# A hybrid diffusion trunk on eight cores: the order of the opening loads, the modulation in pairs, and u accumulated row by row

**Trace summary.** One profiled execution on the slowest core, in us unless ns is written; L12 is line 12 of the kernel. 1 busy time (PEld: TensorE's weight loads), 2 busy tenths in 40 slices (PEclk: granted clock), 3 DMA queues, 4 the chain that ended last, 5 costly groups with the idle time before them and its releaser, 6 DMA issues.

```text
span 2565.7 us, 39737 instructions; the slowest of 8 cores (2555.5 to 2565.7 us)
## 1 busy us (share of the span) xinstructions
PE 2193.6 (85%) x14474; PEld 1245.0 (49%) x14474; DVE 1415.1 (55%) x2310; ACT 713.6 (28%) x1257; POOL 156.2 (6%) x206
## 2 busy tenths in 40 slices
PE   0226999999999177999996999999999999999994
PEld 0113555555555155455553555555555555555552
DVE  3754488889888277455346555555555554111114
ACT  1213234334433177433115222222222221000001
POOL 0000000000000190000000000000000000000000
PEclk9977999999999599999998999999999999999997
DMA  9994688888889860777961333332333325433334
GB/s 170 219 204 125 151 185 188 179 187 186 181 195 182 202 147 2 193 182 199 256 165 47 66 66 66 56 60 52 64 66 66 66 48 155 98 68 57 63 63 174
DMA packets 112925, 327.17 MB, mean 128 GB/s; under 512 B 20960, under 2 KB 73568, under 8 KB 94944
## 3 DMA queue, kind: packets, MB, share of 16 engines
q0 software_dynamic: 26064, 169.95, 38.4%
q1 hardware_dynamic: 86672, 154.68, 19.2%
HBM read 427.54 MB, written 66.98 MB: 193 GB/s over the span
## 4 chain that ended last, share of the span: by engine, by line
PE 73%; DVE 15%; DMA 5%; issue 4%; ACT 1%; another core or an unknown queue 1%; DVEq 1%; SPq 0%; ACTq 0%
PE psum L1659 29%; PE psum L1742 15%; PE psum L712 10%; PE psum L1451 7%; PE psum L768 3%; PE psum L1472 2%; PE psum L1476 2%; DMA aux<-sg_T 1%; DMA Qq<-qk_T 1%; DMA mmask_f<-mmask 1%; PE psum L1343 1%; DVE x L1797 1%; DVE pre_t L534 1%; DVE x L1624 1%
## 5 line engine op out<-in xcount | busy, mean ns | idle before, releaser
L1659 PE MATMUL psum<-xm,wbuf 128*128 128x512 bf16 (+1 forms) x4128 | 746.0, 344 | 4.7 <-DVE accA L1698 4.7
L1659 PEld LDWEIGHTS psum<-xm,wbuf 128*128 128x128 bf16 x4128 | 404.3, 98 | 346.5 <-issue 7.4
L712 PE MATMUL psum<-xm,wbuf 128*128 128x480 bf16 (+1 forms) x2112 | 408.6, 350 | 2.6 <-ACT stage L735 2.5
L1742 PE MATMUL psum<-act,wd 128*128 128x480 bf16 (+1 forms) x2112 | 380.9, 344 | 0.0
L712 PEld LDWEIGHTS psum<-xm,wbuf 128*128 128x128 bf16 x2112 | 206.1, 99 | 176.7 <-issue 19.3
L1742 PEld LDWEIGHTS psum<-act,wd 128*128 128x128 bf16 x2112 | 206.7, 98 | 174.0
L1547 DVE SCALAR_TENSOR_TENSOR x<-psum,modv,x 128x384 f32<-128x384 f32 (+1 forms) x192 | 75.6, 435 | 348.6 <-PE psum L1742 266.1
L1674 ACT ACTIVATE accB<-psum,convb_f,convw_f 128x1280 f32<-128x1280 f32 x44 | 62.4, 1418 | 310.3 <-PE psum L1659 310.3
L735 ACT ACTIVATE stage<-psum 128x480 f32<-128x480 f32 x132 | 69.3, 525 | 276.1 <-PE psum L712 263.5
L1451 PE MATMUL psum<-msrc,wbuf 128*128 128x480 bf16 (+1 forms) x768 | 138.6, 344 | 2.1 <-DVE msrc L1577 2.1
L1674 ACT ACTIVATE accA<-psum,convb_f,convw_f 128x1280 f32<-128x1280 f32 x44 | 62.4, 1418 | 265.7 <-PE psum L1659 263.6
(11 more groups left out here) (260 smaller groups left out, 2804.8 us busy)
## 6 DMA issues: line engine op xcount, KB each, us to landing
wbuf<-wmod POOLq DMA_DIRECT2D x48, 1024.0 KB, 13.3
wbuf<-wupa POOLq DMA_DIRECT2D x22, 1024.0 KB, 8.0
wbuf<-wupb POOLq DMA_DIRECT2D x22, 1024.0 KB, 8.0
wd<-wdown POOLq DMA_DIRECT2D x32, 704.0 KB, 6.3
sg_T<-stage SPq DMA_DIRECT2D x64, 240.0 KB, 7.5
aux<-sg_T SPq DMA_DIRECT2D x64, 240.0 KB, 3.8
x_t<-xT SPq DMA_DIRECT2D x4, 2560.0 KB, 67.7
x<-xT SPq DMA_DIRECT2D x16, 640.0 KB, 32.3
```

What stands on the lines that cost most here:

```text
L712: mm = e.matmul(ps[:, :n_], lhsT=wv[:, k, mi * 128:(mi + 1) * 128], rhs=xm3[:, k, t0:t0 + n_], start=(k == 0), stop=(k == 15))
L1659: mm = e.matmul(psum[:, base + t0:base + t0 + n], lhsT=wv[w][:, k, mi * 128:(mi + 1) * 128], rhs=xm2v[:, k, t0:t0 + n], start=(k == 0), st ...
L1742: mm = e.matmul(banks[ti][:, :n], lhsT=wv[:, k, :], rhs=act3[:, half * 22 + k, t0:t0 + n], start=(half == 0 and k == 0), stop=(half == 1 a ...
```

**Old kernel.**

| | before |
|---|---|
| time, median of 3 | 2582.64 us (2565.36 to 2864.64) |
| profiled execution, its time and its span | 2567.23 us, 2565.7 us |
| spans of the 8 cores | 2555.5 to 2565.7 us |
| mean granted clock of TensorE, by core | 0.942 to 0.956 |
| PE, DVE, ACT busy | 85%, 55%, 28% |
| first u matmul of the unbroken run; first projection of round 0 | 221.93 us; 292.69 us |
| `wmod` matmuls of the opening | 30.7 to 161.5 us |
| DVE busy in 150 to 170 us; DMA share there | 0.94 us of 20; 1.02 |

**Task.**

```python
def layer_forward(x, mod, p, h0_re, h0_im, rope, ctx_kv):
    sh1, sc1, g1, sh2, sc2, g2 = mod            # silu(cond) @ w_mod + b_mod, split in six
    xm = rmsnorm(x, p['norm_mix_g']) * (1.0 + sc1) + sh1
    out, k, v, h_re, h_im = mixer(xm, p, h0_re, h0_im, rope, ctx_kv)
    x = x + g1 * out
    xm2 = rmsnorm(x, p['norm_ffn_g']) * (1.0 + sc2) + sh2
    x = x + g2 * conv_ffn(xm2, p)
    return x, k, v, h_re, h_im

def mixer(...):
    u, q, k, v, g_s, g_a = split(xm @ p['w_in'])
    y_ssm, h_re, h_im = ssm_branch(u, p, h0_re, h0_im)      # scans of both directions
    ...

def ssm_discretize(lam_re, lam_im, log_dt, b_re, b_im):
    lam_bar = exp(lam * exp(log_dt))
    b_bar = ((lam_bar - 1.0) / lam)[..., None] * bmat
```

**Modification.** The token loads come before the weights (POOL waits for the third token block before it issues any weight). The `wmod` blocks come in pairs of a shift block and its scale block (0 and 8, 1 and 9, ...) through three of the buffers, with u's first block in the fourth. A pair's modulation is evicted by ACT, completed by DVE and applied to rows 2p and 2p + 1. PE accumulates all six parts of u's first two tiles at once, row by row, in six PSUM banks. The reciprocal square root of the norm moves from DVE and ACT (square root, reciprocal) to ACT (Ln, Exp). B is no longer in the slabs: it comes with C, and its factor goes into the powers. Each direction has a slab buffer of its own, and both are stored after the last `wmod` blocks have landed.

```diff
-    worder = [("wmod", b) for b in range(16)] + [("wu", b) for b in range(4)]
+    worder = [("wmod", b) for p in range(8) for b in (p, 8 + p)]
+    worder.insert(8, ("wu", 0))
+    worder += [("wu", b) for b in range(1, 4)]
...
+    wslot, wprev, last = {}, {}, {}
+    for i, w in enumerate(worder):
+        wslot[w] = i % NS if i >= 17 else 3 if w[0] == "wu" else (i - (i > 8)) % 3
+        wprev[w] = last.get(wslot[w])
+        last[wslot[w]] = w
...
-            if i >= NS:
-                e.wait_ge(*at("pe_lin", ("w",) + worder[i - NS]))
-            e.dma_start(out=wbuf[i % NS][:, :n], in_=din[nm][b].rearrange("p k n -> p (k n)")).then_inc(
-                *done("w%d" % (i % NS), (nm, b), by=16))
+            if wprev[nm, b]:
+                e.wait_ge(*at("pe_lin", ("w",) + wprev[nm, b]))
+            e.dma_start(out=wbuf[wslot[nm, b]][:, :n], in_=din[nm][b].rearrange("p k n -> p (k n)")).then_inc(
+                *done(wsem(nm, b), (nm, b), by=16))
...
+    CONST0 = (("ssmp", ssmp_t), ("cond", cond_f), ("sgn", sgn), ("bmod", bmod), ("gvec", gvec), ("psw", psw_f), ("mmask", mmask))
...
-            if bi == 1:
-                e.dma_start(out=ssmb_t, in_=din["ssmb"][0].rearrange("p a n -> p (a n)")).then_inc(*done("ld_b", 0, by=16))
+        for b in (14, 7, 15):
+            e.wait_ge(*at(wsem("wmod", b), ("wmod", b)))
         for d in range(2):
             e.wait_ge(*at("pre_dve", (d, "end")))
-            e.dma_start(out=slab_T[d].rearrange("q p n -> p q n"), in_=PS3).then_inc(*done("st_slab", d, by=16))
-            if d == 0:
-                e.dma_start(out=ssmb_t, in_=din["ssmb"][1].rearrange("p a n -> p (a n)")).then_inc(*done("ld_b", 1, by=16))
-        e.wait_ge(*at("st_slab", 1))
+            e.dma_start(out=slab_T[d].rearrange("q p n -> p q n"), in_=PS3[d]).then_inc(*done("st_slab", "all", by=16))
+        e.wait_ge(*at("st_slab", "all"))
 
     def pool_consts(e):
         e.dma_start(out=ident_b, in_=din["ident"]).then_inc(*done("const_b", "all", by=16))
         e.dma_start(out=psw_b, in_=din["psw"]).then_inc(*done("const_b", "all", by=16))
-
-    psm = bank(0)
-
-    def pe_mod_a(e, b):
-        if b == 0:
+        e.wait_ge(*at("ld_x02", "x"))
...
+    def pe_pair(e, p):
+        if p == 0:
             e.wait_ge(*at("scb", "all"))
-        e.wait_ge(*at(wsem("wmod", b), ("wmod", b)))
-        wv = weights("wmod", b, 16)
-        for mi in range(2):
-            ci = b * 2 + mi
-            for k in range(16):
-                mm = e.matmul(psm[:, ci * 2:ci * 2 + 2], lhsT=wv[:, k, mi * 128:(mi + 1) * 128], rhs=scv[:, k, :],
-                              start=(k == 0), stop=(k == 15))
-        mm.then_inc(*done("pe_lin", ("w", "wmod", b)))
+        if p >= 2:
+            e.wait_ge(*at("modv", p - 2))
+        for h, b in enumerate((p, 8 + p)):
+            e.wait_ge(*at(wsem("wmod", b), ("wmod", b)))
+            wv = weights("wmod", b, 16)
+            for mi in range(2):
+                c0 = h * 4 + mi * 2
+                for k in range(16):
+                    mm = e.matmul(pair_bank(p)[:, c0:c0 + 2], lhsT=wv[:, k, mi * 128:(mi + 1) * 128], rhs=scv[:, k, :],
+                                  start=(k == 0), stop=(k == 15))
+            mm.then_inc(*done("pe_lin", ("w", "wmod", b)))
...
+    def pe_u_rows(e, p):
+        if p == 0:
+            nring.cleared(e, (1, 2))
+            e.wait_ge(*at(wsem("wu", 0), ("wu", 0)))
+        wv = weights("wu", 0, 16)
+        for k in (2 * p, 2 * p + 1):
+            e.wait_ge(*at("xm_dve" if k % 2 == 0 else "xm_act", k))
+            for m in range(2):
+                for ti, (t0, n) in enumerate(TB):
+                    mm = e.matmul(bank(u_bank(m, ti))[:, :n], lhsT=wv[:, k, m * 128:(m + 1) * 128], rhs=xm3[:, k, t0:t0 + n],
+                                  start=(k == 0), stop=(k == 15))
+                    if k == 15 and m == 1 and ti == 2:
+                        mm.then_inc(*done("pe_lin", ("wu", m, ti), ("w", "wu", 0)))
+                    elif k == 15:
+                        mm.then_inc(*done("pe_lin", ("wu", m, ti)))
...
     def pe_start(e):
-        for b in range(16):
-            pe_mod_a(e, b)
-            if b in (4, 6, 10, 12):
-                pe_norm1(e, (4, 6, 10, 12).index(b))
+        pe_norm1(e, 0)
+        pe_norm1(e, 1)
+        pe_pair(e, 0)
+        pe_pair(e, 1)
+        pe_norm1(e, 2)
+        pe_norm1(e, 3)
+        for p in range(2, 7):
+            pe_pair(e, p)
+        for p in range(6):
+            pe_u_rows(e, p)
+        pe_pair(e, 7)
+        pe_u_rows(e, 6)
+        pe_u_rows(e, 7)
...
         e.wait_ge(*at("n1_pe", bi))
         if bi >= 1:
-            e.wait_ge(*at("n1_dve", ("rstd", bi - 1)))
-        e.activation(out=rt_t, in_=ring.of("n1_act", ("rt", bi))[:, :320], func=ACT.Sqrt, scale=1.0 / D, bias=EPS).then_inc(
+            e.wait_ge(*at("n1_dve", ("xn", bi - 1)))
+        e.activation(out=rt_t, in_=nring.of("n1_act", ("rt", bi))[:, :320], func=ACT.Ln, scale=1.0 / D, bias=EPS).then_inc(
             *done("n1_act", ("rt", bi)))
+        e.wait_ge(*at("n1_act", ("rt", bi)))
+        e.activation(out=rt_t, in_=rt_t, func=ACT.Exp, scale=-0.5).then_inc(*done("n1_act", ("rstd", bi)))
 
     def dve_norm1(e, bi):
         xb = x3[:, :, bi * 320:(bi + 1) * 320]
-        e.wait_ge(*at("n1_act", ("rt", bi)))
-        if bi >= 1:
-            e.wait_ge(*at("n1_dve", ("xn", bi - 1)))
-        e.reciprocal(out=rs_t, in_=rt_t).then_inc(*done("n1_dve", ("rstd", bi)))
-        e.wait_ge(*at("n1_dve", ("rstd", bi)))
-        e.tensor_tensor(out=xb, in0=xb, in1=rs_t.unsqueeze(1).broadcast_to([128, 16, 320]), op=ALU.mult).then_inc(*done("n1_dve", ("xn", bi)))
-
-    def dve_modv_a(e):
-        e.wait_ge(*at("const0", "all"))
-        e.wait_ge(*at("pe_lin", ("w", "wmod", 15)))
-        e.tensor_tensor(out=modv3[:, 0:32, :], in0=psm[:, 0:64].rearrange("p (c t) -> p c t", t=2),
-                        in1=bmod[:, 0:32].unsqueeze(2).broadcast_to([128, 32, 2]), op=ALU.add).then_inc(*done("modv", "A"))
-        e.wait_ge(*at("modv", "A"))
-        dve_gain(e, a1v, 16, 0, "A")
+        e.wait_ge(*at("n1_act", ("rstd", bi)))
+        e.tensor_tensor(out=xb, in0=xb, in1=rt_t.unsqueeze(1).broadcast_to([128, 16, 320]), op=ALU.mult).then_inc(*done("n1_dve", ("xn", bi)))
...
+    def act_pair(e, p):
+        e.wait_ge(*at("pe_lin", ("w", "wmod", 8 + p)))
+        for h in range(2):
+            for mi in range(2):
+                ci = 16 * h + 2 * p + mi
+                c0 = h * 4 + mi * 2
+                e.activation(out=modv3[:, ci, :], in_=pair_bank(p)[:, c0:c0 + 2], func=ACT.Identity, bias=bmod[:, ci:ci + 1]).then_inc(
+                    *done("modv", p))
+
+    def dve_pair(e, p):
+        k = 2 * p
+        e.wait_ge(*at("modv", p))
+        e.scalar_tensor_tensor(out=a1v[:, k:k + 2, :], in0=modv3[:, 16 + k:18 + k, :], scalar=1.0,
+                               in1=gv[:, 0, k:k + 2].unsqueeze(2).broadcast_to([128, 2, 2]), op0=ALU.add, op1=ALU.mult).then_inc(
+            *done("gain", ("A", p)))
...
+    def dve_apply1(e, p):
+        k = 2 * p
+        if p == 0:
+            e.wait_ge(*at("pre_act", (1, "rn")))
+            e.wait_ge(*at("pre_dve", (1, "end")))
+            e.wait_ge(*at("n1_pe", 3))
+            e.wait_ge(*at("n1_dve", ("xn", 3)))
+        e.wait_ge(*at("gain", ("A", p)))
+        for ci, part in ((0, part_a), (1, part_b)):
+            e.tensor_scalar(out=part(xm3[:, k, :]), in0=part(x3[:, k, :]), scalar1=a1v[:, k, ci:ci + 1], scalar2=sh1[:, k, ci:ci + 1],
+                            op0=ALU.mult, op1=ALU.add).then_inc(*done("xm_dve", k))
+
+    def act_apply1(e, p):
+        k = 2 * p + 1
+        if p == 0:
+            e.wait_ge(*at("pre_dve", (1, "end")))
+            e.wait_ge(*at("n1_pe", 3))
+            e.wait_ge(*at("n1_dve", ("xn", 3)))
+        e.wait_ge(*at("gain", ("A", p)))
+        for ci, part in ((0, part_a), (1, part_b)):
+            e.activation(out=part(xm3[:, k, :]), in_=part(x3[:, k, :]), func=ACT.Identity, scale=a1v[:, k, ci:ci + 1],
+                         bias=sh1[:, k, ci:ci + 1]).then_inc(*done("xm_act", k))
...
-        if d == 1:
-            e.wait_ge(*at("st_slab", 0))
-        tt(all_slabs("L7re"), by_s(rp), by_s(pc), ALU.mult)
-        for nm, by, sc, of_ in (("L7imS", rp, sg_p, ps_), ("LCreS", rn, sg_p, pc), ("LCim", rn, -1.0, ps_)):
+        for nm, by, sc, of_ in (("LCreS", rn, sg_p, pc), ("LCim", rn, -1.0, ps_)):
             n[0] += 1
...
-        tt(tA, bsrc[:, 0], freb, ALU.mult)
-        stt(tB, bsrc[:, 1], sg_p, fimb, ALU.mult, ALU.mult)
-        tt(all_slabs("Ba"), tA, tB, ALU.subtract)
-        tt(tA, bsrc[:, 1], freb, ALU.mult)
-        stt(tB, bsrc[:, 0], sg_p, fimb, ALU.mult, ALU.mult)
-        tt(all_slabs("Bb"), tA, tB, ALU.add)
...
+        P1, P2 = Pc[:, 0:8, :], Ps[:, 0:8, :]
+
+        def eight(t):
+            return t.unsqueeze(1).broadcast_to([128, 8, 64])
+
+        scaled(S["ta"], S["fre"], sg_p, ALU.mult)
```

(196 more changed lines are left out.)

**Effect.** The kernel now needs 1.4% more time.

The changed kernel took 2607.72 us (median of 4 runs, 2598.07 to 2694.88) against 2575.74 us for the kernel before (4 runs). The ratio is 1.0135, with a 95% interval of 1.0108 to 1.0162: slower by 1.35%, where 2552 us, a small gain, had been forecast. The profiled execution took 2598.07 us.

The account below looks back on a forecast made before the run. The prediction took the opening as bound by DVE's chain and, beside it, the weight stream. Round 0 would start near 279 us instead of 292.69, gaining 14 us of 2566 with the rest unchanged: 2552 us, range 2525 to 2574.

Parts of the forecast that it names:

- the loading of the last blocks: In the opening's weight stream: nine `wmod` blocks still to load at 6 us each, last pair landing near 203 us.
- the storing of the slabs beside the weights: After the last pair: 5.4 MB at 226 GB/s take 24 us, more beside u's weights; meeting near 235 us.
- a wait for u's buffers: Between meeting and round 0: no such wait named; 15.8 us to first swap, then three tiles of 8.65 us and small matmuls.
- the forecast start of round 0: End of the opening: round 0 starts near 279 us, against 292.69 before, a gain of 14 us.
- the side that had been tied to stores landing after 250 us: Whole kernel slower than before, needing opening stores landing after 250 us; slower by over 2% had chance 0.04.

**Why the prediction was wrong.**

**The main cause.** The changed kernel is 1.35% slower mainly because its weight stream stops for 78 us in the middle of the opening and ends 57 us later than before, and everything put behind the stream moves with it. PE may not compute the third pair of modulation blocks until ACT has evicted the first; ACT does that only after the norms, one of which waits for DVE's tables; so no weight was issued from 72.4 to 150.7 us, and the DMA share was 0.01 from 96 to 152 us. The last of the opening's modulation blocks landed at 218.4 us, where before the last matmul on them had started at 161.5. With ACT's evictions put ahead of that wait, and nothing else changed, the kernel took 0.9948 of the time before (0.9928 to 0.9968) instead of 1.0135: the stop cost 1.9%, more than the whole loss. Behind the opening nothing changed: from the start of round 0 to the end a core took 2271.7 us before and 2270.6 after (medians of eight).

**The second cause.** The slab stores were put behind the last block. They held the meeting of the engines until 263 us, when PE had ended u's first tiles at 232. Stored as soon as each was finished, with the stop left in, the ratio was 1.0038; with both mended, 0.9895.

**The steps that failed.** The forecast had the stop and the late stores, and still summed to a gain. Three terms of its sum failed: the loading of the last blocks (15 us too short) and the storing of the slabs beside the weights (13 us too short) were mis-sized, and a wait for u's buffers was put at nothing (12 us).

Point by point:

- *DVE's chain gets shorter, and the norm of block 2 ends near 147 us.* Right: 147.2.
- *The weight stream hangs on that chain, since pair 2 needs the eviction of pair 0.* Right, and the largest effect of the change: with the evictions early the ratio was 0.9948 for 1.0135.
- *Nine blocks remain at 6 us, 54 us in all, so the last lands near 203 us.* Too short, in both factors: it took 66 us, from 152.4 to 218.4, and the landing was 15 us late. Ten blocks remained: POOL issues in order, and u's first block, though its buffer was free, stood behind a modulation block whose buffer was not. And 10.84 MB took the 67 us from 152 to 219 us, 6.5 us a block. In that stretch the loads wrote 162 GB/s of bf16 with a DMA share of 1.02; as the weights are float32 in memory, they read about 324 GB/s (an estimate, twice what they wrote). The Trainium skill, "HBM Reference", section "Specifications (TRN2)", gives about 358 GB/s for a core whose neighbour streams too. The loads lie below that by a tenth; a slab store of the kernel before moved 399 GB/s, above it. Which cores are neighbours, and whether they streamed at that time, the rows do not say.
- *The stores take 24 us, a little more beside u's weights, and the meeting is near 235.* From the last block to the meeting 32 us had been allowed; it took 45. The stores landed after 43.85 us, while 3.78 MB of u's and the next weights went through the queues in the same time (from 219 to 264 us the weight queue held 51.8% of the engines and the stores 39.0%). The 24 us were also misread: 226 GB/s is the mean of 17 us in which the store had landed by 204 us, with idle queues for the last five; while it ran, from 194 to 202 us, it moved 399 GB/s. At the single rates, 5.57 MB at 399 GB/s are 14 us and 3.78 MB at 162 are 23, together 37 (an estimate). The two full queues took no less than the one after the other would, so nothing was saved by running them together. With the stores issued as soon as each slab was finished, the second ran before the weights started again and landed after 9.4 us. So what the forecast lacked is the price of the weights beside the stores, and the rate that it took too low hid part of it, by luck. The Trainium skill, "DMA: Bandwidth & Descriptors", section "Queues, rings and completion order", says that each engine takes turns between the queues that have work. The trace agrees in that both moved at once: from 224 to 252 us the weight queue held 68.6% of the engines and the stores 34.9%. The turns themselves are not in it. The meeting came at 263, 28 us late: 15 from the stream and 13 from here.
- *From the meeting 44 us remain to round 0, of which 15.8 to the first swap (PE's first matmul on the scan's tables).* About 56 remained. The 15.8 us were taken from the kernel before, where PE went on at the meeting. Here it went on only at 273.33, 10 us after the meeting, and then took 15.7 us to the first swap. ACT has two buffers for u, SP stores them only behind its wait for the slabs, and PE stood idle for 28.3 us in u's third and fourth tile. This wait was put at nothing; the slip is 12 us, 10 of them this wait by the trace. With u's first two stores issued ahead of the wait for the slabs the ratio was 1.0079, but the first of them still took 32.12 us and PE still waited 20.33, so what the two buffers cost by themselves stays open.
- *The rest of the kernel moves along unchanged.* Right: 2271.7 and 2270.6 us.
- The three slips, 15 + 13 + 12, are the 40 us between the forecast start of round 0 (279) and the measured one (318.75). The change then fell on the side that had been tied to stores landing after 250 us; they landed at 263. The time stayed within 2% of the kernel before, to which the forecast gave a chance of 0.84, but by luck: a small gain was meant and a small loss came.

**What to carry to other kernels.**

A weight stream issued in order through few buffers stops with the slowest engine in the ring that frees them: follow each buffer's release through every engine's program order, to the wait that happens to stand in front of it, before pricing what the stream gains. Moving loads and stores out of the way of each other saves nothing if they are put where another full queue waits: add up what all queues have to move in the stretch, and look for engines that meet behind them. Take the rate of a transfer from the time in which it ran, not from a stretch that it fills in part. And an engine that serves several purposes in order (SP with slabs and with u) turns one late transfer into a wait of an unrelated buffer.

**What the runs showed of the hardware.**

A store of one size took from 3 to 32 us, by what else was in the queues. u's tile of 320 KB landed in 3.0 us in the opening of the kernel before (median of eight); with the slab stores early, issued beside weight loads and slab reads, the slowest took 18.3 us; issued behind the slab stores, 32.1 us.

Weight blocks issued together on one queue landed one after the other, not together: of four issued within 2 us when the stream of the changed kernel started again, the first landed at 160.3 us and the last at 180.9, 6.9 us apart on average. u's block, which stood second among them and was needed last, landed at 167.3, and PE could start on the next modulation blocks at 174.0 and 181.0. So it pushed them back by its full length.

Two full queues saved nothing by running together: 5.57 MB of stores beside 3.78 MB of weight loads took 43.85 us, where the rates of each alone (399 and 162 GB/s) give 37 one after the other (an estimate). A slab store of 2720 KB with the queues nearly to itself landed after 9.4 us.
